# Context states as split products over two channel tiles, four u tiles split, and one chunk of x loaded earlier

## The edit

Four things. (1) The states of two channel tiles are computed at once, as split products: b and the weighted x get `_hi` halves from ScalarE and `_lo` halves from VectorE, and TensorE issues three fp32r matmuls of 256 columns per direction and token tile, for four pairs instead of eight tiles. Pairs 0 to 2 are issued at n = 5, 7 and 9, ahead of that step's transposes, pair 3 after gv tile 3. (2) The four u tiles (14 to 17) join the tiles with split halves; `xo_pair` is made at n = 13 instead of 24 and 26. (3) Chunk 3 of x is loaded ahead of the last pieces of the first two weight tiles, and those pieces are split after chunk 3 instead of after chunk 2. (4) Some SBUF tensors are placed elsewhere, ScalarE's middle tap moves within its step, and counts of the semaphores follow.

```diff
@@ -68,7 +68,7 @@
-PAIRED = [*range(42, 45), *range(49, 58)]
+PAIRED = [*range(14, 18), *range(42, 45), *range(49, 58)]
@@ -253,8 +266,10 @@
             if v < 2:
                 pe.wait_ge((bias_copied, rows_read)[v], 1)
+                if v == 1:
+                    pe.wait_ge(own_turned, KD - 1)
             elif v == THREE + 2:
-                pe.wait_ge(state_read, KD)
+                pe.wait_ge(state_read, KD // 2)
@@ -303,6 +318,16 @@
+        OPERANDS = [("b", 0), *(("xw", j) for j in range(4)), ("b", 1), *(("xw", j) for j in range(4, KD))]
+
+        def operand_step(*operand):
+
+            return OPERANDS.index(operand) + 1
+
+        def operand_parts(kind, i):
+
+            return (b_tok[:, i], b_hi[i][:], b_lo[:, i]) if kind == "b" else (xw[:, i % 2], xw_hi[:, i % 2], xw_lo[:, i % 2])
@@ -326,9 +351,10 @@
                 load_x(2)
+                load_x(3)
                 for n in range(2):
                     sp.dma_start(w_raw[:, n, 4:KD].rearrange("p k f -> p (k f)"), a["w_tiles"][n][:, 4 * P:D]).then_inc(w_in[n], 16)
-                for k in range(3, NX):
+                for k in range(4, NX):
                     load_x(k)
@@ -444,17 +470,19 @@
-                def state(j):
-
-                    pe.wait_ge(xw_ready, 2 * j + 2)
-                    pe.wait_ge(b_taken, 8)
-                    if j:
-                        pe.wait_ge(state_read, j)
+                def states_of(p):
+
+                    pe.wait_ge(operand_low, operand_step("xw", 2 * p + 1))
+                    if p:
+                        pe.wait_ge(state_read, p)
+                    b = p // 2
                     for d in range(2):
+                        out = ps[:, M[2], 2 * P * d:2 * P * (d + 1)].rearrange("p (j n) -> p j n", j=2)
                         tiles = range(1 - d, NCTX - d)
                         for t in tiles:
-                            mm = pe.matmul(ps[:, M[2], P * d:P * (d + 1)], b_tok[:, j // 4, d, t], xw[:, j % 2, t],
-                                           start=t == tiles[0], stop=t == tiles[-1])
+                            pe.matmul(out, b_hi[b][:, d, t], xw_hi[:, :, t], start=t == tiles[0], stop=False)
+                            pe.matmul(out, b_lo[:, b, d, t], xw_hi[:, :, t], start=False, stop=False)
+                            mm = pe.matmul(out, b_hi[b][:, d, t], xw_lo[:, :, t], start=False, stop=t == tiles[-1])
                     mm.then_inc(state_full, 1)
@@ -690,10 +718,10 @@
+                    if n in (5, 7, 9):
+                        states_of((n - 5) // 2)
                     if n >= 5:
                         turn(n - 1)
-                    if n >= 5:
-                        state(n - 5)
@@ -704,7 +732,7 @@
                     if n in PAIRED:
-                        pe.wait_ge(operand_low, 1)
+                        pe.wait_ge(operand_low, len(OPERANDS) + 1)
@@ -720,12 +748,10 @@
-                    if m in (0, 1):
-                        state(5 + m)
                     if m == 1:
                         turn(NALL - 1)
                     if m == 3:
-                        state(7)
+                        states_of(3)
@@ -870,7 +896,7 @@
-                    if k == 2:
+                    if k == 3:
                         for n in range(2):
                             act.wait_ge(w_in[n], 16)
                             act.activation(w_hi[:, n, 4:KD], w_raw[:, n, 4:KD], ACT.Identity).then_inc(w_high, 1)
@@ -913,10 +939,18 @@
+                def operand_high_part(kind, i):
+                    raw_part, hi, lo = operand_parts(kind, i)
+                    if kind == "b":
+                        act.wait_ge(b_taken, 4 * i + 4)
+                    else:
+                        act.wait_ge(xw_ready, 2 * i + 2)
+                    act.activation(hi, raw_part, ACT.Identity).then_inc(operand_high, 1)
@@ -950,23 +984,36 @@
+                    if n == 13:
+                        act.wait_ge(rows_out, 48)
+                        act.wait_ge(xo_ready, 4)
+                        act.activation(xo_pair[:, 0], xo[:, :, 1:OWN + 1], ACT.Identity).then_inc(operand_high, 1)
+                    if n - 1 < NALL and n not in (3, 4, 5):
+                        middle_tap(n - 1)
+                    if n == 5:
+                        operand_high_part("b", 0)
+                        operand_high_part("xw", 0)
+                    if 5 <= n < NALL + 1:
+                        operand_high_part("xw", n - 4)
+                    if n == 7:
+                        operand_high_part("b", 1)
+                    if n == NALL + 2:
+                        operand_high_part("xw", KD - 1)
@@ -1166,11 +1210,16 @@
+                def operand_low_part(kind, i):
+                    raw_part, hi, lo = operand_parts(kind, i)
+                    dve.wait_ge(operand_high, operand_step(kind, i))
+                    dve.tensor_tensor(lo, raw_part, hi.bitcast(F32), ALU.subtract).then_inc(operand_low, 1)
+
                 def weigh_x(j):
 
                     dve.wait_ge(turned, j + 3)
                     if j >= 2:
-                        dve.wait_ge(state_full, j - 1)
+                        dve.wait_ge(state_full, j // 2)
@@ -1311,8 +1360,17 @@
+                    if n == 5:
+                        operand_low_part("b", 0)
+                        operand_low_part("xw", 0)
                     if n - 1 < NALL and n not in (3, 4, 5):
                         taps(n - 1)
+                    if 5 <= n < NALL + 1:
+                        operand_low_part("xw", n - 4)
+                    if n == 7:
+                        operand_low_part("b", 1)
+                    if n == NALL + 2:
+                        operand_low_part("xw", KD - 1)
@@ -1360,7 +1421,7 @@
                     if n - 1 in PAIRED:
-                        add_cross(n - 1, gates[:, i], unit_read)
+                        add_cross(n - 1, {"u": u, "gate": gates}[kind][:, i], unit_read)
```

More of the change, by code:

```diff
@@ L117, in build_program @@
         w_ctx, grow_e = sb("w_ctx", [P, NCTX, SH]), sb("decay_ctx", [P, 2, NCTX, SH])
-        cross, ff_t = sb("cross", [P, 2, OWN]), sb("ff_t", [P, 2, OWN])
-        sq_ring, sq_total, root2 = sb("sq_ring", [P, 2, OWN]), sb("sq_total", [P, OWN]), sb("root2", [P, OWN])
-        wdt, wdt_s = sb("wdt", [P, KD, 32]), sb("wdt_s", [P, KD, 2, 32], F32R)
+        with ExitStack() as s0:
+            cross, ff_t = sb("cross", [P, 2, OWN], F32, s0), sb("ff_t", [P, 2, OWN], F32, s0)
+            sq_ring, sq_total, root2 = (sb("sq_ring", [P, 2, OWN], F32, s0), sb("sq_total", [P, OWN], F32, s0),
+                                        sb("root2", [P, OWN], F32, s0))
+            wdt, wdt_s = sb("wdt", [P, KD, 32], F32, s0), sb("wdt_s", [P, KD, 2, 32], F32R, s0)
+        with ExitStack() as s0:
+            b_hi1 = sb("b_hi1", [P, 2, NCTX, P], F32R, s0)
+        pad_7 = sb("pad_7", [P, 2152])
         with ExitStack() as s1:
@@ L127, in build_program @@
             with ExitStack() as s0:
[L128 to L131, removed]
+                with ExitStack() as s00:
+                    pad = sb("pad_0", [P, 2 * NCTX * P], F32, s00)
+                    dt_in, dt_u, dt_l, dt_e = (sb("dt_" + n, [P, 9, 32], F32, s00) for n in ("in", "u", "l", "e"))
+                with ExitStack() as s00:
+                    xw, pad = sb("xw", [P, 2, NCTX, P], F32, s00), sb("pad_8", [P, 2 * NCTX * P], F32, s00)
+                    b_tok = sb("b_tok", [P, SG, 2, NCTX, P], F32, s00)
+                xw_lo, xw_hi = sb("xw_lo", [P, 2, NCTX, P], F32R, s0), sb("xw_hi", [P, 2, NCTX, P], F32R, s0)
+                b_lo = sb("b_lo", [P, SG, 2, NCTX, P], F32R, s0)
                 xh = sb("xh", [P, 2, KD, HALO], F32R, s0)
                 root_r = sb("root_r", [P, REST], F32, s0)
-                dt_raw, halves_sum = sb("dt_raw", [64, TX], F32, s0), sb("halves_sum", [64, 32], F32, s0)
+                with ExitStack() as s00:
+                    b_hi0 = sb("b_hi0", [P, 2, NCTX, P], F32R, s00)
+                dt_raw, xin_last = sb("dt_raw", [64, TX], F32, s0), sb("xin_last", [P, TX], F32, s0)
+                halves_sum = sb("halves_sum", [64, 32], F32, s0)
                 onehot, table, rel_b = (sb("onehot_sb", [NBUCKET + 1, 512], F32, s0), sb("bias_table", [NBUCKET + 1, HEADS], F32, s0),
                                         sb("rel_b", [NBUCKET, HEADS], F32, s0))
-                ac_row, xin_last = sb("ac_row", [SH, 2, OWN], F32, s0), sb("xin_last", [P, TX], F32, s0)
+                ac_row = sb("ac_row", [SH, 2, OWN], F32, s0)
+        b_hi = (b_hi0, b_hi1)
         bias_row = onehot[0:HEADS]
@@ L753, in late_operand @@
                     if kind == "c":
-                        pe.wait_ge(operand_low, 1 + k + 1)
+                        pe.wait_ge(operand_low, len(OPERANDS) + 1 + k + 1)
                     elif kind == "out":
@@ L914, in keep_own, with keep_states @@
                                    ACT.Identity).then_inc(own_turned, 1)
-                def keep_state(j):
```

(28 more changed lines are left out.)

## The program it belongs to

```python
def encoder_layer(x, rel_bias, p):
    xn = rms_norm(x, p['norm_mix_g'])
    proj = xn @ p['w_in']
    q, k, v, gu, gv, z, xbc, dt_raw, gates = jnp.split(proj, _split_points(IN_WIDTHS), axis=-1)
    ...

def spatial_gating(u, v, ln_g, ln_b, w_s, b_s):
    u = jax.nn.gelu(u)
    ...
    return u * sv.reshape(b, s, GMLP_WIDTH)

def ssd_chunked(x, dt, a, bm, cm):
    xdt = (x.astype(jnp.float32) * dt[..., None]).reshape(b, nc, L, g, j, p)
    acum = jnp.cumsum((dt * a).reshape(b, nc, L, g, j), axis=2)
    ...
    decay_to_end = jnp.exp(acum[:, :, -1:] - acum)
    states = jnp.einsum('bclgn,bclgj,bclgjp->bcgjpn', bc, decay_to_end, xdt)
    ...
```

## Where the time went without the edit

| | before |
|---|---|
| time, median of 3 runs | 536.15 us (535.78 to 537.87) |
| profiled execution, its own time | 536.06 us |
| its span (slowest core) | 534.5 us (cores 532.3 to 534.5) |
| granted TensorE clock of the cores | 0.997 to 1.0 |
| busy: PE / DVE / ACT / POOL | 98% / 64% / 52% / 14% of the span |
| mean DMA | 173 GB/s |

### One profiled run, no edit

One profiled execution on the slowest core, in us unless ns is written; L12 is line 12 of the kernel. 1 busy time (PEld: TensorE's weight loads), 2 busy tenths in 40 slices (PEclk: granted clock), 3 DMA queues, 4 the chain that ended last, 5 costly groups with the idle time before them and its releaser, 6 DMA issues.

```text
span 534.5 us, 10913 instructions; the slowest of 8 cores (532.3 to 534.5 us)
## 1 busy us (share of the span) xinstructions
PE 522.0 (98%) x3670; PEld 498.3 (93%) x3670; DVE 342.4 (64%) x587; ACT 276.3 (52%) x491; POOL 73.8 (14%) x86
## 2 busy tenths in 40 slices
PE   6899999999999999999999999999999999999997
PEld 4789999999999999988979988999999999999996
DVE  3777698345555116678876556776379888766664
ACT  4856425312223056661938883453357777655551
POOL 0000000000000000000000013454154555400000
PEclk9999999999999999999999999999999999999999
DMA  8970113105006337867758841668688787877870
GB/s 198 295 240 4 40 44 118 42 12 147 1 2 170 147 118 199 233 202 255 216 163 252 250 154 63 204 203 279 199 251 257 248 251 252 232 259 224 254 218 14
DMA packets 29090, 92.33 MB, mean 173 GB/s; under 512 B 4291, under 2 KB 7939, under 8 KB 28652
## 3 DMA queue, kind: packets, MB, share of 16 engines
q1 hardware_dynamic: 28140, 87.26, 52.9%
q10 hardware_dynamic: 896, 4.37, 3.3%
HBM read 90.85 MB, written 2.86 MB: 175 GB/s over the span
## 4 chain that ended last, share of the span: by engine, by line
PE 92%; DMA 2%; DVE 2%; SPq 1%; ACT 1%; issue 1%; POOL 0%; DVEq 0%; ACTq 0%; POOLq 0%
PE ps L400 22%; PE ps L389 21%; PE ps L402 9%; PE ps L393 8%; PE ps L394 8%; PE ps L395 8%; PE ps L456 4%; DMA stage<-in_x_T 2%; PE ps L440 1%; PE ps L583 1%; PE ps L557 1%; PE ps L603 1%; PE ps L598 1%; PE ps L569 1%; PE ps L623 1%
## 5 line engine op out<-in xcount | busy, mean ns | idle before, releaser
L1137 DVE TENSOR_TENSOR w_lo<-w_raw,w_hi 128x1024 fp32r<-128x1024 f32 x98 | 120.6, 1231 | 35.4 <-ACT w_hi L828 35.2
L828 ACT ACTIVATE w_hi<-w_raw 128x1024 fp32r<-128x1024 f32 x98 | 103.0, 1053 | 54.7 <-PE ps L395 30.3
L389 PEld LDWEIGHTS ps<-xo,w_raw 128*128 128x128 f32 x480 | 70.6, 189 | 3.3 <-issue 3.1
L389 PE MATMUL ps<-xo,w_raw 128*128 128x172 f32 (+1 forms) x480 | 73.4, 310 | 0.0
L400 PE MATMUL ps<-hg,w_hi 128*128 128x344 f32 x256 | 69.7, 355 | 0.6 <-DVE ff_t L1357 0.6
L400 PE MATMUL ps<-hidden,w_hi 128*128 128x344 f32 x256 | 69.2, 353 | 0.0
L402 PE MATMUL ps<-hg,w_lo 128*128 128x172 f32 x256 | 61.9, 242 | 0.0
L402 PE MATMUL ps<-hidden,w_lo 128*128 128x172 f32 x256 | 61.9, 242 | 0.0
L393 PE MATMUL ps<-xr,w_hi 128*128 128x300 f32 x160 | 48.5, 303 | 2.1 <-DVE xr L1203 2.1
L400 PEld LDWEIGHTS ps<-hg,w_hi 128*128 128x128 f32 x256 | 48.1, 188 | 1.0 <-issue 1.0
L402 PEld LDWEIGHTS ps<-hg,w_lo 128*128 128x128 f32 x256 | 49.0, 191 | 0.0
(11 more groups left out here) (266 smaller groups left out, 953.7 us busy)
## 6 DMA issues: line engine op xcount, KB each, us to landing
w_raw<-in_w_tiles SPq DMA_DIRECT2D x144, 512.0 KB, 4.8
decay<-s_ac_rows ACTq DMA_DIRECT2D x4, 516.0 KB, 7.5
s_bias_rows<-s_bias_row ACTq DMA_DIRECT2D x1, 2048.0 KB
stage<-in_x_T SPq DMA_DIRECT2D x3, 514.0 KB, 8.2
xin_more<-in_x_T SPq DMA_DIRECT2D x3, 514.0 KB, 11.4
grown<-s_ac_pairs SPq DMA_DIRECT2D x2, 688.0 KB, 11.1
w_mix_sb<-in_w_mix SPq DMA_DIRECT2D x1, 1032.0 KB, 11.2
bias<-s_bias_rows SPq DMA_DIRECT2D x1, 1026.0 KB, 8.0
```

The source lines that it names most:

```text
L389: return pe.matmul(out, w_raw[:, n % NRAW, k], x, start=first, stop=last)
L828: act.activation(w_hi[:, m % NPART], w_raw[:, n % NRAW], ACT.Identity).then_inc(w_high, 1)
L1137: dve.tensor_tensor(w_lo[:, s], w_raw[:, n % NRAW], w_hi[:, s].bitcast(F32), ALU.subtract).then_inc(w_low, 1)
```

## Forecast, written ahead of the run

TensorE, busy 98% of the span, was taken to bound the kernel, so TensorE time removed counts, less new waits. Sum: 536.15 - 4.7 (states) - 1.5 (u tiles) - 0.9 (start) + 0.3 (wait) = 529.3 us, range 527.3 to 532.3.

## On the chip

Change in run time: -1.1%.

| | before | after |
|---|---|---|
| time, median of all | 535.96 us (4 runs, from 535.68) | 530.54 us (4 runs) |
| the same at full clock | 535.96 us | 530.23 us (3 runs, 529.80 to 530.84) |
| ratio of after to before | | 0.989, 95% interval 0.986 to 0.992 |
| profiled execution, its own time | 536.06 us | 529.80 us |
| its span (slowest core) | 534.5 us | 528.2 us (cores 526.6 to 528.2) |

The account below looks back on a forecast made before the run.

Parts of the forecast that it names:

- the states: State matmuls on TensorE: 144 split matmuls of 256 columns take 16.7 us instead of 21.4 us, 4.7 us less.
- The u tiles: Four u tiles on TensorE: split form takes 1.97 us a tile instead of 2.34, 1.5 us less in all.
- The start: Loading of x: TensorE's 2.57 us wait before chunk 3 goes, step 4 starts near 22.8 us, 0.9 us gained.
- a new wait of nearly 2 us: At the start, before step 4: TensorE waits nearly 2 us, as ScalarE still reaches chunk 4's second part near 21.04 us.
- The wait for split parts: Before the first pair of states: perhaps half a microsecond of splitting work not hidden, entered in the sum as 0.3 us.
- the way to slower that was forecast: State steps and convolution tiles wait for split parts: 13 us of VectorE work exposed against 7 gained, 542 us; slower 0.04.

## Afterwards

### Why the prediction was right, and where its terms were off

The forecast was 529.3 us from a kernel of 536.15, and 530.5 us was measured (530.2 us at full clock). The mechanism forecast was that TensorE bounds the kernel, so what leaves TensorE leaves the time, and work added to VectorE and ScalarE in their idle time costs nothing. That held. The gain came out 5.7 us where 6.9 were forecast. Three terms were forecast too large, by 0.6, 0.9 and 0.4 us; a wait charged at 0.3 us that did not come and a gain of 0.35 us that nobody forecast made up for a third of that. So the total is nearer than its terms, and to that extent by luck.

**The main cause: the states, forecast at 4.7 us, measured at 4.1 us.** Between the transposes before the first states and the first u tile, two cores gained 4.11 us each. With the states' matmuls alone put back to f32 of 128 columns (places and splitting work kept) the kernel took 534.6 us, 4.4 us above the changed kernel's 530.2 us. About three quarters of the 5.7 us are this. The term was a little too large because a split matmul of 256 columns was priced by the column at 0.116 us, from a mixture of 428 and 300 columns, and takes 0.120; for 144 of them that is 0.6 us.

**Both halves of the new form are needed, which the forecast did not say.** An f32 matmul costs TensorE 0.223 us for 128 columns and 0.432 us for 256, about 1.7 ns a column at either width; with f32 over two channel tiles the kernel took 533.9 us. Three split matmuls cost 0.36 us for 256 columns, which beats 0.43, but 0.33 us for 128, which loses to 0.22: with split halves one channel tile at a time, a core at full clock took 542.8 us against 527.5. From 428 columns down to 256 a split matmul gets cheaper with its columns (0.195, then 0.120 us), and from 256 to 128 it hardly does (0.111 us).

What may give such a floor is the load of the stationary operand that goes with every matmul. The profiles show one load record a matmul, with PEld busy in all 7.99 us of the stretch of narrow states. But it is busy in all 4.31 us of a pair at 256 columns too, and a load's own rate is not to be read from that, so this is argued and not shown. The Trainium skill, page "TensorE: Matmul & The Clock Gate", section "LDWEIGHTS (loading the stationary operand)", puts a load at its columns divided by 1.2, in ns; by that 128 columns take 107 ns, an estimate from that page, and the measured 111 ns lies 4 ns above it. The Trainium skill, same page, section "Back-to-back issue gap", has about 81 ns for each matmul of 128 columns in a sustained stream; these fp32r matmuls took 111 ns, and here the measurement decides. The Trainium skill, page "FP8 and Floating Point Precision", section "TensorE Precision Notes", says that true FP32 goes through the array in four passes; 1.69 ns a column is 4.06 cycles of the 2.4 GHz that these stretches were granted, so the trace agrees.

**The u tiles, forecast at 1.5 us, measured at 0.6 us.** This is the step that failed most. The forecast took 0.247 us for a matmul of 344 columns plus one of 172, by dividing a 31% share of the chain of waits by 672 such pairs. The pair takes 0.265 us (a u tile 2.12 us for eight), so a tile saves 0.22 us and not 0.37 against its f32 form of 2.34 us. The share was the wrong ruler, for two reasons. The page rounds it: the chain's shares of the kernel before to one more digit are

```profile
by line: PE ps L400 22.4%; PE ps L389 20.5%; PE ps L402 9.3%; PE ps L393 8.0%; PE ps L394 7.9%; PE ps L395 7.8%; PE ps L456 4.0%; DMA stage<-in_x_T 1.8%; PE ps L440 1.3%; issue 1.2%; PE ps L583 1.2%; PE ps L557 1.1%; PE ps L603 1.1%; PE ps
```

and 31.7% gives 0.252 us a pair. And the chain leaves TensorE for ScalarE and VectorE in a part of the first feed-forward layer (the two lines make up 82% of it between 390.5 and 461 us, and 98% between 461 and 532 us), while TensorE goes on multiplying, so not all 672 pairs are on it. Of the saving of 4 x 0.22 us some is lost where the u tiles meet their neighbours: from the first u tile to the first product behind the two f32 tiles that follow, the changed kernel takes 14.68 us, and 15.29 us both before and with the four u tiles whole again, 0.61 us. Why the pair costs 0.265 us, when 516 columns at the rate of wide split matmuls (0.454 ns) would be 0.234, is not shown. A split matmul of 342 columns takes 0.156 us, which would leave 0.109 us for the one of 172 columns, the same floor as at 128; but inside a pair the starts lie 0.19 and 0.08 us apart, so that division is argued.

**The start, forecast at 0.9 us with a new wait of nearly 2 us, measured at 0.5 to 0.7 us.** Of the eight chunks of the input, the fourth was to be loaded ahead of the last weight pieces. The wait of 2.57 us before it did go, and on no core of the profile after was there one left. A wait before the fifth took its place, but of 0.2 us on the same core and not of 2. The step that failed is that ScalarE would still reach the fifth chunk's second part at 21.04 us: it reached it at 18.57 us, since the last weight pieces had landed, all but 0.2 us, when it was done with the fourth chunk. The forecast was too large all the same, as the profile of before that was read was of the core with the longest wait there. Its gain was 3.0 us. Over the cores, the wait before the fourth or fifth chunk was 1.2 us in two profiles with the old order and 0.4 us in five with the new, and the first transposes began at 57.47 and 56.99 us against 56.3 to 57.1 us. The other core that was followed gained only 0.2 us, as its wait in the first chunk, ahead of all that was reordered, happened to be 2.46 us in the profile of after and 0.66 us in that of before. That wait differs from 0 to 2.9 us from core to core in either order.

**The wait for split parts, charged at 0.3 us, was not there.** The forecast expected TensorE to wait up to half a microsecond before the first pair of states. VectorE needed 12.9 us for the new low halves (2 x 2.03 for b, 8 x 1.11 for x), close to the 13 forecast, and had the last part ready 1.2 us before TensorE asked for the first pair of states. TensorE had no wait between 85 and 215 us in either kernel, so the way to slower that was forecast (542 us, with 13 us of VectorE's work exposed) never opened.

**A gain that nobody forecast: 0.35 us in the first feed-forward layer.** Both cores that were followed gained it there. TensorE's waits in before (core 5) and in after (core 7), each line us in total, times, longest:

```profile
PE ps L400 <- DVE ff_t L1357: 0.6, 2, 0.3
```

```profile
PE ps L426 <- DVE ff_t L1418: 0.2, 1, 0.2
```

All eight cores show 0.5 or 0.6 us before and 0.2 or 0.3 after. The cores of the five kernels with one thing put back or altered show 0.2 to 0.4 us too, so the wait does not come back when the form of the states' matmuls, the split u tiles or the order of the loads is put back, each by itself. What brings the gain was not tested; the places of the tensors, the middle tap and the earlier split of the u tiles' input are left.

The measured terms, 4.1 + 0.6 + 0.5 + 0.35 = 5.55 us, agree with the 5.7 us between the medians within the spread of either kernel's runs (1 us and more).

### What to carry to other kernels

Before an f32 matmul is replaced by three split ones, price both per instruction at their own widths: in this kernel f32 cost 1.7 ns a column and a split matmul had a floor of 0.11 us, so at 128 columns splitting lost half as much again and at 256 it won a sixth. Look for a second tile that shares the stationary operand and widen first. Take the price of a short instruction from the distance between two starts in a timeline, not from a rounded share of the chain, and the price of a short tile from a stretch that takes in its neighbours. Take the price of a wait in a load phase from all cores, as the slowest core's profile may show the worst one, and compare before and after on the same core.

### What the runs showed of the hardware that was not expected

- An fp32r matmul of 128 columns took 0.111 us, hardly less than 0.120 us for 256, while from 256 to 428 columns the time followed the columns (0.195 us). f32 matmuls had no such floor down to 128 columns: 0.223, 0.293 and 0.432 us for 128, 172 and 256 columns.
- Where the load order changed, the wait of TensorE moved by one chunk, on most cores, and became shorter (1.2 to 0.4 us on average), while the wait in chunk 0 differed from 0 to 2.9 us from core to core under both orders.
